# A hybrid decoder on one core: VectorE makes one of the indexer's four first weight rests, and each engine runs one program through all stages

## The chip, the core and the metric

One core of a Trainium2 chip runs the whole program. The metric is device microseconds of one execution. The engines are named TensorE (PE in the profile; its weight loads are PEld), VectorE (DVE), ScalarE (ACT), GpSimd (POOL) and SyncE (SP, which issues most transfers). Each runs a program of its own, in order, and they meet through semaphores.

## What is computed

Two layers over 512 rows of 1024 floats. Each layer has a mixer, a cross-attention into 256 memory rows, and 16 experts of which each row takes two. The mixer projects the normalised rows with one matrix, cut here to the part that matters:

```python
h = rms_norm(x, norm_mix[l])
z = h @ w_in[l]
(g_q, g_k, g_v, g_lr, g_r, d_q, d_k, d_v, i_q, i_k, i_w, c_u) = jnp.split(z, split_at, axis=-1)
...
dots = jnp.einsum('bthd,bsd->bths', qx, k_idx_f) * (IDX_DIM ** -0.5)
score = jnp.einsum('bths,bth->bts', jax.nn.relu(dots), wx)
_, sel = lax.top_k(score, topk)
...
mix = jnp.concatenate([o_gla, o_dsa, o_conv], axis=-1)
x = x + mix @ w_out[l]
x = x + memory_cross_attention(rms_norm(x, norm_x[l]), rms_norm(mem, norm_mem[l]), ...)
x = x + hierarchical_moe(rms_norm(x, norm_ffn[l]), ...)
```

The indexer's queries are i_q (512 columns), its keys i_k; with them each row selects 128 keys for the sparse attention.

## The kernel before

**Products in three passes.** A large product is made from fp32r operands: ScalarE copies an operand to its "head" (rounded), and another engine subtracts, giving the "rest". Each product of two operands is then three products: head by head, rest by head, head by rest (line 642). Narrow products, and those of the out projection, take fp32 operands as they are (lines 659, 1394).

**The head of a layer.** The transposed normalised rows hT are ready in two halves. ScalarE makes hT_head in two halves of four chunks (line 896), then the heads of the indexer's 512 columns in four quarters (line 902), and counts each on the semaphore heads_in: 1 and 2 for the rows, 3 to 6 for the quarters. VectorE makes hT_rest in two halves (line 1051), counted on sig_abs. GpSimd makes the four rests of the quarters (iq_rest, line 1222), counted on rests_in, and then the rests of four later chunks of weights (chunk_rest, line 1228). TensorE multiplies the 88 narrow columns first (line 659: keys of the indexer, low-rank gates, head weights), then the first quarter (split_project, lines 617 to 643), then the gates' products (line 733), then the other three quarters, then the dots (line 748). Quarter n goes to one of two banks by turns, and waits until ScalarE has emptied the quarter before the last (line 884). For the first quarter TensorE waits for the head and the rest of its weights, and for hT_rest by halves, ahead of chunks 0 and 4.

In the second layer hT_head lies where x lay, so ScalarE waits for the store of x (the semaphore s_kept, line 1885) before it.

**The stages and the meetings.** Each layer has two blocks (`with nc.Block()`, lines 554 and 1362): the mixer up to its gated output, and the rest, with the experts' loops. At the end of a block each engine finishes its instructions and all meet, with GpSimd counting; only then does the next block begin. There are four such ends: two inside the layers, one between them, one at the end of the program.

**The end of the mixer.** VectorE multiplies the three tiles of gated linear attention by their gates (line 1213, semaphore odone); ScalarE passes the two tiles of the convolution through Silu (line 1024). Meanwhile TensorE has begun the out projection: of the eight row and column halves the first three have their products with the attention's three tiles (line 845). SyncE waits for three transfers. The next block begins on TensorE with the other five chunks of the first half (line 1394, three gated tiles, then the two of the convolution), on ScalarE with the squares of the memory's rows (line 1579), and on SyncE with six loads for the cross-attention (from line 1365, into places where gates and masks lay).

Of the kernel before, what the change touches and what calls it, by code (L numbers as in the profile page):

```python
# [128 lines left out]
def program(nc, A, out):  # L129
    ctx = ExitStack()  # L130
    with ctx:
# [270 lines left out]

        for l in range(L):
# [150 lines left out]
            with nc.Block() as block:  # L554
                @block.sync
                def _(sp):

                    if l:
                        sp.sem_clear(numbers(moe_sems))
                    else:  # L560
                        for t in range(NT):
                            sp.dma_start(x[:, t, :], A["x"][0, P * t:P * t + P, :]).then_inc(s_xt[t], 16)
                        for n in range(NSLOT):
                            load_chunk(sp, l, n)
                        sp.dma_start(onehot, A["onehot"]).then_inc(s_tables, 16)
                        sp.dma_start(small[0:NB, 56:56 + AH], A["rel_bias"]).then_inc(s_tables, 16)
                        sp.dma_start(cmask[:, :], A["cmask"]).then_inc(s_tables, 16)
                    for n in range(NSLOT, len(CHUNKS)):
                        sp.wait_ge(sN["proj_done"], max(m for m, j in enumerate(JOBS) if j[0] == n - NSLOT) + 1)
                        load_chunk(sp, l, n)  # L570
                        if n == NSLOT and l == 0:
                            sp.wait_ge(s_line, 2)
                            sp.dma_start(bline.rearrange("(h j) -> h j", j=384), line).then_inc(s_toep, 16)
                            sp.wait_ge(s_toep, 16)
                            sp.dma_start(skew[0:P * AH * 384].rearrange("(p i) -> p i", p=P),
                                         bass.AP(tensor=bline.tensor, offset=0, ap=[[0, P], [1, AH * 384]])).then_inc(s_toep, 16)
                            sp.wait_ge(s_toep, 32)
                            sp.dma_start(bfar[:, :], A["rel_bias"][NB - 1:NB, :].to_broadcast([P, AH]))\
                              .then_inc(s_toep, 16)
                            sp.dma_start(toep[:, :, :], bass.AP(tensor=skew.tensor, offset=P - 1,  # L580
                                                                ap=[[AH * 384 - 1, P], [384, AH], [1, 2 * P]])).then_inc(s_toep, 16)
                    if l == 0:

                        for at in range((MINB - 1) * P, MAXB * P, S):
                            sp.dma_start(yrows[at:at + S, :], A["x"][0, :, :]).then_inc(s_zero, 16)
                    sp.dma_start(one_head, A["heads"].rearrange("p (n c) -> p n c", c=P)).then_inc(sN["wor_in"], 16)
                    sp.wait_ge(sN["proj_done"], BEFORE_STEPS)
                    for t in range(NT):
                        rows = xrows[P * t:P * t + P, :] if l else A["x"][0, P * t:P * t + P, :]
                        sp.dma_start(x[:, t, :], rows).then_inc(s_xt[t], 16)  # L590

                    w = A["w_out"][bass.ds(l, 1)].rearrange("o (c p) n -> p (o c) n", p=P)
                    sp.wait_ge(sN["proj_done"], done("gv"))
                    sp.dma_start(view(arena, SLOT, 4, D), w[:, GC:GC + 4, :]).then_inc(sN["wor_in"], 16)
                    sp.wait_ge(sN["proj_done"], done("o"))
                    sp.dma_start(view(arena, 0, GC, D), w[:, 0:GC, :]).then_inc(sN["wo_in"], 16)
                    sp.dma_start(wo[KD - 1], w[:, KD - 1, :]).then_inc(sN["wo_in"], 16)
                    sp.wait_ge(sN["proj_done"], NJ)
                    sp.dma_start(mem, A["mem"][0].rearrange("(n p) d -> p n d", p=P)).then_inc(sN["mem_in"], 16)
                    sp.wait_ge(sN["pv_done"], NS)  # L600
                    sp.dma_start(wckv, layer("w_ckv").rearrange("o (c p) n -> p (o c) n", p=P)).then_inc(sN["wckv_in"], 16)
                    if l == 0:
                        sp.wait_ge(s_zero, 32)
                    sp.wait_ge(sN["mem_in"], 16)
                    sp.wait_ge(sN["wo_in"], 32)
                    sp.wait_ge(sN["wckv_in"], 16)

                @block.tensor
                def _(pe):
                    if l == 0:  # L610
                        pe.wait_ge(s_const, 16)
                        for t in range(NT):
                            row_turned(pe, t)
                            idle_products(2)
                    pe.wait_ge(sN["rows_hT"], NT)
                    pe.wait_ge(sN["rows_hA"], NT)

                    def split_project(n):

                        chunk, col, width, kind, name, i = JOBS[n]  # L620
                        wl = w_rest[k_of(chunk)]
                        if chunk == 1:
                            wh = iq_head
                            pe.wait_ge(sN["heads_in"], 3 + i)
                            pe.wait_ge(sN["rests_in"], 1 + i)
                        else:
                            m = SPLIT.index(chunk)
                            wh = w_head[m % 2]
                            pe.wait_ge(sN["heads_in"], 7 + m)
                            pe.wait_ge(sN["rests_in"], 5 + m)  # L630
                        for c in range(KD):
                            if name == "iq" and i == 0 and c % 4 == 0:

                                pe.wait_ge(sN["sig_abs"], c // 4 + 1)
                            if kind == "T":
                                o, at = ps[n % 2][0:width, :], slice(col, col + width)
                                pairs = ((wh[:, c, at], hT_head[:, c, :]), (wl[:, c, at], hT_head[:, c, :]), (wh[:, c, at], hT_rest[:, c, :]))
                            else:
                                o, at, tile = ps[n % 2][:, 0:width], slice(col, col + width), slice(P * i, P * i + P)
                                pairs = ((hT_head[:, c, tile], wh[:, c, at]), (hT_head[:, c, tile], wl[:, c, at]), (hT_rest[:, c, tile], wh[:, c, at]))  # L640
                            for a, (lhs, rhs) in enumerate(pairs):
                                last = nc.tensor.matmul(o, lhs, rhs, start=(c == 0 and a == 0), stop=(c == KD - 1 and a == 2))  # L642
                        last.then_inc(sN["proj_done"], 1)

                    def project(n, chunks=range(KD)):
                        chunk, col, width, kind, name, i = JOBS[n]
                        k = chunk % NSLOT
                        first = JOBS.index(next(j for j in JOBS if j[0] == chunk))
                        if n == first and 0 in chunks:
                            pe.wait_ge(s_w[k], 16 * sum(len(CHUNKS[c]) for c in range(k, chunk + 1, NSLOT)))  # L650
                        if n >= 2 and 0 in chunks:
                            pe.wait_ge(sN["proj_out"], n - 1)
                        w = chunk_at(chunk)
                        if chunk == 1 or chunk in SPLIT:
                            split_project(n)
                            return
                        for c in chunks:
                            if kind == "T":
                                last = nc.tensor.matmul(ps[n % 2][0:width, :], w[:, c, col:col + width], hT[:, c, :],  # L659
                                                        start=(c == 0), stop=(c == KD - 1))  # L660
                            else:
                                last = nc.tensor.matmul(ps[n % 2][:, 0:width], hT[:, c, P * i:P * i + P],
                                                        w[:, c, col:col + width], start=(c == 0), stop=(c == KD - 1))
                        if KD - 1 in chunks:
                            last.then_inc(sN["proj_done"], 1)
# [58 lines left out]
                    for n in range(done("ik") + 1):  # L724
                        project(n)
# [1512 lines left out]
```

## Time and profile before

| what | value |
|---|---|
| three runs | 1593.9, 1594.17 and 1599.06 us; median 1594.17 |
| the profiled execution | 1596.4 us, of which the span from first to last instruction is 1594.6 |
| TensorE, weight loads beside it | busy 94% and 66% of the span |
| VectorE, ScalarE, GpSimd | 74%, 54%, 32% |
| DMA over the span | 312.73 MB, mean 196 GB/s |
| mean granted clock of TensorE | 0.968 |

The span has two halves that look alike, one for each layer: some 320 us of mixer, 170 us of cross-attention and routing, and 300 us of experts. In a row of a timeline the first number is the start, the second the duration, both in us; in brackets stands how long the engine was idle before, and what ended that. A busy engine is not one that bounds: what counts is which engine the others wait for at a given place.

### The profile page before, as it was taken

The numbers are of one execution on the slowest core, as the hardware profiler recorded it, in microseconds if no ns is written. First come the engines' busy times: TensorE is split into PE (matmuls) and PEld (weight loads), VectorE is DVE, ScalarE is ACT, GpSimd is POOL, SyncE is SP. The second block draws the span as 40 slices with busy tenths as digits, with TensorE's granted clock in tenths as the row PEclk, the third lists the DMA queues.
The fourth block names the chain that finished last, engine by engine and source line by source line (L and its number), as shares of the span: only waits on it lengthen the run. The fifth ranks groups of instructions, "written<-read, shape, count | busy, mean of one in ns | idle before, by whom it ended". The sixth has DMA issues, their size and how long they took to land. (4 is left out here: it accounts for less than half of the span.)

```text
span 1594.6 us, 20007 instructions
## 1 busy us (share of the span) xinstructions
PE 1499.0 (94%) x6614; PEld 1058.3 (66%) x6614; DVE 1185.7 (74%) x1744; ACT 855.5 (54%) x1244; POOL 507.8 (32%) x226
## 2 busy tenths in 40 slices
PE   7999999999899999999789998999998999999996
PEld 4786565545577888877556865655455778887773
DVE  3797599541369999999747966895414699999997
ACT  5642323531448787788475413235215477788881
POOL 3242123100003666553542421231000046554444
PEclk9999989999889999999899999899998899999998
DMA  6244201324018999999641530013140279999995
GB/s 219 86 106 157 93 1 53 122 66 158 1 67 283 396 398 399 398 399 399 212 166 41 126 124 1 12 42 132 55 158 1 106 280 399 399 398 399 399 400 195
DMA packets 151484, 312.73 MB, mean 196 GB/s; under 512 B 33158, under 2 KB 46380, under 8 KB 151228
## 3 DMA queue, kind: packets, MB, share of 16 engines
q1 hardware_dynamic: 140300, 271.39, 47.1%
q0 software_dynamic: 6624, 24.12, 4.0%
q10 hardware_dynamic: 4496, 16.40, 2.6%
q8 instruction: 36, 0.59, 0.2%
q14 instruction: 28, 0.23, 0.0%
HBM read 287.76 MB, written 29.50 MB: 199 GB/s over the span
## 5 line engine op out<-in xcount | busy, mean ns | idle before, releaser
L1903 POOL TENSOR_TENSOR rest_w_down<-arena,head_w_down 128x2048 fp32r<-128x2048 f32 x30 | 188.3, 6276 | 195.0 <-ACT head_w_down L1310 195.0
L1315 DVE TENSOR_TENSOR rest_w_down<-arena,head_w_down 128x2048 fp32r<-128x2048 f32 x30 | 150.5, 5017 | 14.8 <-ACT head_w_down L1310 14.8
L1315 DVE TENSOR_TENSOR rest_w_gate<-arena,head_w_gate 128x2048 fp32r<-128x2048 f32 x64 | 145.9, 2280 | 0.1
L1315 DVE TENSOR_TENSOR rest_w_up<-arena,head_w_up 128x2048 fp32r<-128x2048 f32 x64 | 143.5, 2283 | 0.3 <-ACT head_w_up L1310 0.3
L1310 ACT ACTIVATE head_w_gate<-arena 128x2048 fp32r<-128x2048 f32 x60 | 114.8, 1919 | 40.3 <-DMA arena<-in_w_gate 39.8
L1310 ACT ACTIVATE head_w_down<-arena 128x2048 fp32r<-128x2048 f32 x60 | 115.2, 1927 | 37.7 <-DMA arena<-in_w_down 37.3
L1310 ACT ACTIVATE head_w_up<-arena 128x2048 fp32r<-128x2048 f32 x64 | 121.8, 1944 | 9.0 <-DMA arena<-in_w_up 9.0
L1850 POOL DMA_INDIRECT xg<-hrows,slot_tok x2 | 5.1, 2544 | 378.1 <-DVE slot_tok L1841 378.1
L659 PE MATMUL ps<-hT,arena 128*128 128x512 f32 x224 | 108.6, 616 | 0.0
L1299 PE MATMUL ps<-head_w_gate,xg_head 128*128 128x512 f32 x256 | 104.7, 409 | 4.0 <-DVE xg_rest L1328 3.3
L1289 PE MATMUL ps<-head_w_down,he_head 128*128 128x512 f32 x240 | 99.3, 414 | 6.7 <-DVE rest_w_down L1315 4.1
L1125 DVE SCALAR_TENSOR_TENSOR mixr<-arena,cf,mixr 128x512 f32<-128x512 f32 x120 | 98.4, 820 | 4.2
L1301 PE MATMUL ps<-head_w_gate,xg_rest 128*128 128x512 f32 x256 | 100.9, 394 | 0.0
L1300 PE MATMUL ps<-rest_w_gate,xg_head 128*128 128x512 f32 x256 | 100.6, 393 | 0.0
L1299 PE MATMUL ps<-head_w_up,xg_head 128*128 128x512 f32 x256 | 99.8, 390 | 0.1
L1301 PE MATMUL ps<-head_w_up,xg_rest 128*128 128x512 f32 x256 | 99.6, 389 | 0.0
L1300 PE MATMUL ps<-rest_w_up,xg_head 128*128 128x512 f32 x256 | 99.6, 389 | 0.0
L1291 PE MATMUL ps<-head_w_down,he_rest 128*128 128x512 f32 x240 | 94.1, 392 | 0.0
L1290 PE MATMUL ps<-rest_w_down,he_head 128*128 128x512 f32 x240 | 93.6, 390 | 0.0
L642 PE MATMUL ps<-hT_head,w_rest 128*128 128x512 f32 x224 | 88.1, 393 | 0.0
L1896 POOL DMA_INDIRECT xg<-hrows,idx x28 | 76.4, 2728 | 21.1 <-POOL idx L1909 21.1
L1322 ACT ACTIVATE xg_head<-ps,cf 128x128 fp32r<-128x128 f32 x256 | 69.4, 379 | 24.4 <-PE ps L1560 16.4
(344 smaller groups left out, 3462.8 us busy)
## 6 DMA issues: line engine op xcount, KB each, us to landing
arena<-in_w_gate SPq DMA_DIRECT2D x64, 1024.0 KB, 10.3
arena<-in_w_up SPq DMA_DIRECT2D x64, 1024.0 KB, 11.3
arena<-in_w_down SPq DMA_DIRECT2D x64, 1024.0 KB, 10.6
arena<-in_w_in SPq DMA_DIRECT2D x10, 1536.0 KB, 6.8
yrows<-yb ACTq DMA_DIRECT2D x30, 512.0 KB, 6.3
arena<-in_w_in SPq DMA_DIRECT2D x4, 2048.0 KB, 8.1
x<-in_x SPq DMA_DIRECT2D x8, 512.0 KB, 14.2
arena<-in_w_in SPq DMA_DIRECT2D x16, 256.0 KB, 5.0
```

The costliest lines, as they stand in the source:

```text
L642: last = nc.tensor.matmul(o, lhs, rhs, start=(c == 0 and a == 0), stop=(c == KD - 1 and a == 2))
L659: last = nc.tensor.matmul(ps[n % 2][0:width, :], w[:, c, col:col + width], hT[:, c, :], start=(c == 0), stop=(c == KD - 1))
L1125: do(nc.vector.scalar_tensor_tensor(o, cin[:, i, j:j + S], convw[:, i, j:j + 1], o, ALU.mult, ALU.add))
L1289: nc.tensor.matmul(out, ah, bh, start=(c == 0), stop=False)
L1290: nc.tensor.matmul(out, ah, bl, start=False, stop=False)
L1291: last = nc.tensor.matmul(out, al, bh, start=False, stop=(c == n - 1))
L1299: nc.tensor.matmul(ps[q][:, :], xh[:, c, :], wh[q][:, c, :], start=(c == 0), stop=False)
L1300: nc.tensor.matmul(ps[q][:, :], xh[:, c, :], wl[q][:, c, :], start=False, stop=False)
L1301: last = nc.tensor.matmul(ps[q][:, :], xl[:, c, :], wh[q][:, c, :], start=False, stop=(c == KD - 1))
L1310: nc.scalar.activation(wh[q][:, part(q, j), :], raw[q][:, part(q, j), :], ACT.Copy).then_inc(s_head[q], 1)
L1315: nc.vector.tensor_tensor(wl[q][:, c, :], raw[q][:, c, :], wh[q][:, c, :].bitcast(F32), ALU.subtract).then_inc(s_split[q], 1)
L1903: nc.gpsimd.tensor_tensor(wl[2][:, c, :], raw[2][:, c, :], wh[2][:, c, :].bitcast(F32), ALU.subtract)\
```

## The change

Two things. VectorE takes over the rest of the indexer's first quarter from GpSimd, between the two halves of the rows' rest; the numbers that others wait for on sig_abs and rests_in move by one. And there is one block around both layers, so that the three meetings before the last are gone; what they kept in order is now said by waits of SyncE (for the gated tiles, the second sums of the convolution, the masks) and of TensorE (for each of five tiles of the first half), and the convolution's Silu is counted on gr_ready. SyncE's three waits at the end of the mixer are left out. The other lines of the diff only move to the left.

```diff
+        block = ctx.enter_context(nc.Block())
         for l in range(L):
...
-            with nc.Block() as block:
                 @block.sync
...
-                    sp.wait_ge(sN["mem_in"], 16)
-                    sp.wait_ge(sN["wo_in"], 32)
-                    sp.wait_ge(sN["wckv_in"], 16)
...
                         if chunk == 1:
                             wh = iq_head
                             pe.wait_ge(sN["heads_in"], 3 + i)
-                            pe.wait_ge(sN["rests_in"], 1 + i)
+                            if i:
+                                pe.wait_ge(sN["rests_in"], i)
                         else:
...
-                            pe.wait_ge(sN["rests_in"], 5 + m)
+                            pe.wait_ge(sN["rests_in"], 4 + m)
                         for c in range(KD):
                             if name == "iq" and i == 0 and c % 4 == 0:
-                                pe.wait_ge(sN["sig_abs"], c // 4 + 1)
+                                pe.wait_ge(sN["sig_abs"], 3 if c else 2)
...
                     for i in range(2):
                         act.wait_ge(sN["a_done"], i + 1)
-                        act.wait_ge(sN["sig_abs"], i + 3)
+                        act.wait_ge(sN["sig_abs"], i + 4)
...
                         act.wait_ge(sN["cnorm"], i + 1)
-                        do(nc.scalar.activation(mixr[:, 3 + i, :], ..., ACT.Silu, ...), wait=False)
+                        do(nc.scalar.activation(mixr[:, 3 + i, :], ..., ACT.Silu, ...), "gr_ready", wait=False)
...
-                    for k, c in enumerate((slice(0, 4), slice(4, KD))):
-                        dve.wait_ge(sN["heads_in"], k + 1)
+                    def rows_rests(c):
                         do(nc.vector.tensor_tensor(hT_rest[:, c, :], hT[:, c, :], hT_head[:, c, :].bitcast(F32), ALU.subtract), "sig_abs", wait=False)
+
+                    dve.wait_ge(sN["heads_in"], 1)
+                    rows_rests(slice(0, 4))
+                    dve.wait_ge(sN["heads_in"], 3)
+                    do(nc.vector.tensor_tensor(w_rest[1][:, :, 0:P], chunk_at(1)[:, :, 0:P], iq_head[:, :, 0:P].bitcast(F32), ALU.subtract), "sig_abs",
+                       wait=False)
+                    rows_rests(slice(4, KD))
...
-                    for i in range(4):
+                    for i in range(1, 4):
                         iq_rest(i)
...
-            with nc.Block() as block:
                 @block.sync
                 def _(sp):
+
+                    sp.wait_ge(sN["odone"], GC)
+                    sp.wait_ge(sN["conv_sums"], 2)
+                    sp.wait_ge(sN["bm_done"], NS)
                     sp.dma_start(wcq, ...).then_inc(sN["wc_in"], 16)
...
                         for c in order[3 if n < STARTED else 0:]:
+                            if n == 0:
+                                pe.wait_ge(sN["odone" if c < GC else "gr_ready"], c + 1 if c < GC else c - GC + 1)
                             a = mixg[:, c, P * t:P * t + P] if c < GC else mixr[:, c - GC, P * t:P * t + P]
```

## Rows read from the trace of the kernel before

**Rows 1.** TensorE's waits, 20 to 56 and 805 to 843 us: total, times, longest.

```profile
PE ps L642 <- POOL w_rest L1222: 1.3, 1, 1.3
PE ps L748 <- ACT mixg L884: 0.7, 1, 0.7
...
PE ps L642 <- POOL w_rest L1222: 2.6, 1, 2.6
```

**Rows 2.** Timeline of the first layer's head: start, duration, engine, line, what.

```profile
29.52 0.47 PE L642 MATMUL ps<-hT_head,iq_head 128*128 128x512 f32 x1 [1.31 <-POOL w_rest L1222]
...
24.23 1.04 ACT L902 ACTIVATE iq_head<-arena 128x1024 fp32r<-128x1024 f32 x1
...
24.77 2.29 DVE L1051 TENSOR_TENSOR hT_rest<-hT,hT_head 128x2048 fp32r<-128x2048 f32 x1
...
25.35 3.91 POOL L1222 TENSOR_TENSOR w_rest<-arena,iq_head 128x1024 fp32r<-128x1024 f32 x1 [24.94 <-ACT iq_head L902]
```

**Rows 3.** Two lines over the whole span: count, duration in ns min/median/max.

```profile
L1222 POOL TENSOR_TENSOR w_rest<-arena,iq_head x8: 2358/2391/3907, 25.4 to 821.1; 128x1024 fp32r<-128x1024 f32 x8
...
L2187 DVE TENSOR_TENSOR rest_w_gate<-arena,head_w_gate x4: 1208/3114/5034, 767.7 to 1567.0; 128x1024 fp32r<-128x1024 f32 x4
```

**Rows 4.** Timeline of the second layer's head.

```profile
806.98 7.07 PE L659 MATMUL ps<-hT,w_first 128*88 128x512 f32 x16 [0.46 <-PEq L1362]
816.66 0.47 PE L642 MATMUL ps<-hT_head,iq_head 128*128 128x512 f32 x1 [2.61 <-POOL w_rest L1222]
...
819.47 0.39 PE L642 MATMUL ps<-hT_head,iq_head 128*128 128x512 f32 x1
...
807.77 1.91 ACT L896 ACTIVATE hT_head<-hT 128x2048 fp32r<-128x2048 f32 x1 [1.79 <-DMA xrows<-x]
...
811.39 1.04 ACT L902 ACTIVATE iq_head<-arena 128x1024 fp32r<-128x1024 f32 x1
...
834.81 0.60 ACT L884 ACTIVATE mixg<-ps 128x512 f32<-128x512 f32 x1
...
812.51 3.90 POOL L1222 TENSOR_TENSOR w_rest<-arena,iq_head 128x1024 fp32r<-128x1024 f32 x1 [23.09 <-ACT iq_head L902]
```

**Rows 5.** Timeline at the first meeting; then line 554 over the span.

```profile
325.70 0.59 PE L845 MATMUL ps<-arena,mixr 128*128 128x512 f32 x1
...
327.79 2.81 PE L1394 MATMUL ps<-arena,mixg 128*128 128x512 f32 x6 [1.50 <-PEq L554]
...
325.82 1.42 DVE L1213 TENSOR_TENSOR mixg<-mixg,arena 128x512 f32<-128x512 f32 x2
...
326.24 0.80 ACT L1024 ACTIVATE mixr<-mixr,cf 128x512 f32<-128x512 f32 x1
...
327.76 0.37 SPq L1365 DMA_DIRECT2D arena<-in_w_cq  x1
...
L554 SPq DRAIN  x2: 7/7/7, 322.0 to 1114.5; - x2
...
  PE ps L1394: 3.0, 2
```

**Rows 6.** Two stretches: length, busy PE, PEld, DVE, ACT, POOL, clock, DMA, GB/s.

```profile
327.80:386.00 58.20, 58.20 (x181) 30.87 (x182) 17.91 (x30) 9.94 (x19) 0.00 (x0) 1.00 0.21 67
1120.70:1178.00 57.30, 57.30 (x177) 30.07 (x178) 17.92 (x30) 9.94 (x19) 0.00 (x0) 1.00 0.21 62
```

**Rows 7.** The same view of stretches at full and at half clock.

```profile
825.40:828.80 3.40, 3.40 (x9) 2.65 (x9) 0.00 (x0) 3.35 (x5) 3.08 (x1) 0.50 0.00 0
...
36.00:48.00 12.00, 12.00 (x52) 9.24 (x53) 7.00 (x8) 11.82 (x12) 7.12 (x2) 1.00 0.43 114
...
1211.20:1221.30 10.10, 8.84 (x45) 6.48 (x42) 4.85 (x7) 3.57 (x11) 0.00 (x0) 0.50 0.00 0
```

**Rows 8.** Timeline of VectorE and GpSimd in the experts' loop.

```profile
519.61 7.96 POOL L1903 TENSOR_TENSOR rest_w_down<-arena,head_w_down 128x2048 fp32r<-128x2048 f32 x1 [4.34 <-ACT head_w_down L1310]
...
518.60 4.48 DVE L1315 TENSOR_TENSOR rest_w_up<-arena,head_w_up 128x2048 fp32r<-128x2048 f32 x2
```

More of the change, by code:

```diff
@@ new lines, in _, with gather, rest, rows @@
+            @block.gpsimd
+            def _(gp):
+                def gather():
+                    gp.indirect_dma_start(out=xg[:, :], out_offset=None, in_=hrows,
+                                          in_offset=bass.IndirectOffsetOnAxis(ap=idx[:, :], axis=0)).then_inc(s_ga[l], 16)
+                def rest(n):
+                    gp.wait_ge(s_head[2], 2 * n)
+                    c = part(2, 0)
+                    nc.gpsimd.tensor_tensor(wl[2][:, c, :], raw[2][:, c, :], wh[2][:, c, :].bitcast(F32), ALU.subtract)\
+                      .then_inc(s_split[3], 1)
+                def rows(n, copied):
+                    gp.wait_ge(sN["x_free"], n - 1)
+                    gp.nop(nofuse=True)
+                    nc.gpsimd.tensor_copy(idx[:, :], slot_tok[:, bass.ds(n - 1, 1)]).then_inc(sN["idx"], 1)
+                    gp.wait_ge(sN["idx"], copied)
+                    gp.nop(nofuse=True)
+                    gather()
+                with gp.Fori(1, last_two_out(gp)) as k:
+                    rows(k + 2, k)
+                    rest(k)
+                last, second_last = block_count(gp), last_two_out(gp)
+                rest(second_last)
+                gp.wait_ge(s_head[2], 2 * last)
+                c = part(2, 0)
+                nc.gpsimd.tensor_tensor(last_rest[:, c, :], last_raw[:, c, :], last_head[:, c, :].bitcast(F32), ALU.subtract)\
+                  .then_inc(s_split[3], 1)
+                gp.wait_ge(s_ys, 16 * last)
+                gp.wait_ge(*split(2, 1, second_last))
+                gp.wait_ge(s_used[1], last)
+                gp.nop(nofuse=True)
+                for t in range(NT):
+                    gather_rows(gp, LOW, t)
+                    gather_rows(gp, HIGH, t)
@@ new lines, in _ @@
+                weights_rest(dve, 1, 1, 1)
+                gates_made(engine(dve, cm_))
+                gated(1)
+                before_gated(2)
+                h_rest(1)
+                weights_rest(dve, 2, 1, 1)
+                gated(2)
+                with dve.Fori(1, last_two_out(dve)) as k:
+                    before_gated(k + 2)
+                    outputs(k)
+                    h_rest(k + 1)
+                    weights_rest(dve, 2, 1, k + 1)
+                    gated(k + 2)
+                last = block_count(dve)
```

2692 lines of the change are left out of this document (1323 added, 1369 removed).

## The prediction

> **What bounds the kernel now.** I read the waits of TensorE first, then the timelines around the two places that the diff touches, then the stretches behind them, to see whether a gain there lasts.
>
> In the 36 us in which the first layer's indexer is projected TensorE stands still only twice: 1.3 us for GpSimd's first rest (line 1222) and 0.7 us for ScalarE's copy of the last quarter. In the second layer it waits 2.6 us for the same rest [rows 1]. In the timeline of the first layer the indexer's first quarter (line 642) starts at 29.52, 1.31 behind the end of the narrow product before it (line 659), so that one ended at 28.2. The head of its weights was made from 24.23 to 25.27; GpSimd took 3.91 us, to 29.26, for the rest of that head [rows 2]. Its usual time for such a piece is 2.39 us, the median of eight [rows 3]: the first was held up by VectorE's rest of the rows, 24.77 to 27.06, and ended 2.2 us behind that one. The second layer is alike, but its rows' heads start late, at 807.77, set by a transfer (the store of x); GpSimd works from 812.51 to 816.41 and TensorE starts the quarter at 816.66 [rows 4].
>
> The timeline at the end of the mixer shows the meeting: TensorE issues its last early product at 325.70, and the first one behind the meeting at 327.79, idle for 1.50 between them by the profile; the two meetings of this kind cost its line 1394 3.0. VectorE's third gated tile ended at 327.24, ScalarE's last Silu at 327.04 [rows 5]. Behind each, TensorE is busy for 58.2 of 58.2 us and 57.3 of 57.3 at full clock, so what starts it earlier moves all of that stretch [rows 6]. The experts' loads further on are released by the work before them, so they move with it.
>
> The bound is thus a chain handed from engine to engine, and each of the four places is on it. What a measurement of this kernel can tell from no change is about 0.3%, 4.8 us.
>
> **The change, part by part.** The sum is made against the profiled execution, 1596.4 us (span 1594.6). The median of the three runs, 1594.17, is 2.2 lower; I take the difference off the median.
>
> *First layer's head.* GpSimd loses one of four pieces, VectorE gets it, between its two halves of the rows' rest. VectorE's first half ends by 24.8; it then waits for the first head of the weights, 25.27. That wait is new, and queued behind it is the second half, which before started at 24.77 [rows 2]; TensorE alone waits for that one. The piece on VectorE is not in this trace. Nearest is its subtraction of as many floats (128x1024) at line 2187: 1.21 at the least, 5.03 at the most, with GpSimd in its way [rows 3]. I take 1.21, since GpSimd has nothing to do until the second head is ready, 1.04 later. So: piece 25.33 to 26.54, second half (2.29) to 28.8. TensorE is free at 28.2, with all that the first four chunks need. The last four need the second half; 12 products, 2.81 by the second layer (816.66 to 819.47 [rows 4]), bring it to 31.0, 2.2 later than needed. Gain 1.3, the whole idle time. At 5.03 it would be a loss of about 1.
>
> GpSimd's other pieces follow VectorE's second half, at 28.8, and end at 31.2, 33.6 and 36.0. TensorE wants the first of them after 24 products at the earliest, 5.6 from 28.2: 33.8. Nothing is charged; without that cover it would be 2.4 a piece.
>
> *Second layer's head.* Without the meeting TensorE's narrow product starts 0.46 earlier, at 806.52, and ends at about 813.5. The rows' heads can't start before 807.77, as the store of x releases them and not the meeting. First head of the weights done at 812.43, piece 812.49 to 813.70, TensorE at 813.85 instead of 816.66: 2.8 [rows 4]. The second half ends at 815.9; the products reach it at 816.7, with 0.8 to spare. At 5.03 for the piece: a loss of 1.
>
> Behind this wait the granted clock stood at half, 1.2 GHz, from 825.4 to 828.8, while TensorE was busy throughout [rows 7]: 3.4 us for 1.7 us of work. In the first layer, where it had waited 1.3 us and not 2.6, no such stretch follows: 36 to 48 is at full clock [rows 7]. With the wait down to 0.4 I expect it not to come: 1.7, less 0.3 for what is late next: the last quarter needs a bank that ScalarE empties (line 884 at 834.81 [rows 4]), and ScalarE's work before that moves by 2.8 only. So 1.4; bounds 0 and 1.7.
>
> *Two meetings in the middle of the layers.* TensorE can go on at 326.2, when its last early product is through. The first gated tile is there by 325.82; each further chunk (three take 2.81) finds its tile ready, at 326.5 and 327.24, and the two Silu tiles, the last at 327.04, come after them [rows 5]. So 1.5 each, 3.0 in all. Five waits are added to TensorE's queue, all met when it comes to them. No row prices a met wait alone; the first quarter's 12 products carry three or more within their 2.81, 0.23 each, so 0.1 bounds them together. SyncE gets three waits ahead of the cross-attention's loads; they are met at 327.24, against 327.76, when it issues them now. What it drops had been met by 322.0 [rows 5]. Queued behind are six loads, whose first user comes after those 58 us of products. Cost nothing; without that cover, what one load takes.
>
> *The meeting between the layers* is the 0.46 counted above. The one at the program's end stays.
>
> Sum: 1.3 + 2.8 + 1.4 + 3.0 = 8.5. From 1596.4 that is 1587.9, from the median **1585.7**.
>
> **Where a rule and the trace differ.** Between VectorE's piece and its second half GpSimd's second piece comes up, at about 26.3, while VectorE works. Who is next? In the experts' loop GpSimd's subtraction was issued at 519.61, within the first of two of VectorE's. Those two ran undisturbed, 518.60 to 523.08. GpSimd ended at 527.57, some 4.5 behind them [rows 8]: VectorE kept its turn, and I count on that. The Trainium skill, "SBUF — State Buffer", section "Who interferes with whom", says that issue order decides, and that who issues first has the shared pair of ports for the whole instruction. By that rule GpSimd would be next here, and the time about 1588, or 1598.5 and more if it kept on; the trace speaks against it.
>
> **The rivals.**
> 1. *Only the heads, or only the meetings, pay.* A wait takes the meeting's place, say TensorE's new ones, so 3.0 falls away: 1588.7. Or the heads' gain is lost before the dots, to VectorE's gates or ScalarE's copies, with 3.0 left: 1591.2. Against both: TensorE full behind the meetings [rows 6], and only 0.7 of waiting ahead of the dots [rows 1]. That a meeting stays at each stage's end belongs here: 1588.7.
> 2. *GpSimd takes its turn first, and keeps it.* What decides is whether VectorE's second half of the rows or GpSimd's second piece follows at 26.5 and at 813.7. If GpSimd keeps on as VectorE does, three pieces (7.2) go first: the second half runs from 33.7 to 36.0 and from 820.9 to 823.2. Before, TensorE passed that point 2.81 after its start, at 32.4 and 819.47 [rows 4]: 3.6 and 3.7 lost, 3.0 won at the meetings: 1598.5, and 1600.2 with a stretch at half clock in the first layer as well. Slower. For it: nothing shows that GpSimd's claim is treated here as in that loop. Against it: the rows of that loop.
> 3. *GpSimd takes one turn.* Second half 2.4 later: 0.2 lost of the first gain, 1.6 of the second, the half clock perhaps back: 1588.
>
> **How the numbers follow.** Forecast 0.75; rival 1 0.13; rival 2 0.06; rival 3 0.06. The forecast's own range is 1583 to 1588: the half clock may stay (plus 1.4), and a like stretch may come or go elsewhere; one of 10 us lay in the second cross-attention, TensorE busy for 8.8 of it [rows 7], and starts fall otherwise now. Range **1583 to 1591**: it takes in rivals 1 and 3 and leaves out rival 2 and the tails. Of the three runs one was at 1599.06, so a median can be off a little. Faster by over 0.3% means below 1589.4: the forecast nearly whole, half of rival 1, most of rival 3: 0.81. Within 0.3%: 0.12. Slower: 0.07.
>
> **What would show it.** In the profile after, in both layers line 642 starts within 0.6 us of the end of the narrow products; VectorE has a 128x1024 subtraction of about 1.2 between the two rests of the rows, and GpSimd's first piece ends about 2.4 behind the second; no half clock near 820; the products of line 1394 follow the early ones without a gap, both times. Wrong it is if the rows' second rest starts later than that piece ends (rivals 2 and 3), if TensorE stands at the tiles' new waits, or if these four are there and the span is still less than 6 shorter: then something behind swallowed it.

## The result, and the profile after the change

The changed kernel took 1583.28 us (median of five, 1580.42 to 1586.21) against 1594.17 (1593.90 to 1601.99): a ratio of 0.9926 [0.99, 0.9952], 11.8 us less by the ratio. 8.5 were forecast, and by the ratio the time, 1582.4, lies just below the range. The profiled execution took 1583.28, its span is 1581.3 against 1594.6.

The sizes must be read with this beside them: the same two kernels, measured twice more, gave 0.9951 [0.9933, 0.9969] and 0.9952 [0.9926, 0.9977], 7.8 and 7.7 less. Single executions lay between 1585.7 and 1603.3 before and between 1579.9 and 1594.4 after. A part of that spread is traced to its places further down.

**Waits of TensorE** in the two heads, after the change (us in all, times, longest); first layer, 20 to 58, then second layer, 800 to 843:

```profile
PE ps L746 <- ACT mixg L882: 0.7, 1, 0.7
PE ps L746 <- ACT scratch L935: 0.2, 1, 0.2
...
PE ps L640 <- DVE hT_rest L1049: 1.0, 1, 1.0
```

GpSimd's rest, 1.3 and 2.6 in [rows 1], is gone from both. In its place, in the second layer, stands VectorE's second rest of the rows.

**Timeline of both heads**, VectorE, GpSimd and TensorE (start, duration):

```profile
25.67 1.23 DVE L1054 TENSOR_TENSOR w_rest<-arena,iq_head 128x1024 fp32r<-128x1024 f32 x1 [0.45 <-ACT iq_head L900]
26.82 4.47 DVE L1049 TENSOR_TENSOR hT_rest<-hT,hT_head 128x2048 fp32r<-128x2048 f32 x1
26.67 9.19 POOL L1227 TENSOR_TENSOR w_rest<-arena,iq_head 128x1024 fp32r<-128x1024 f32 x3 [26.25 <-ACT iq_head L900]
28.01 0.80 PE L640 MATMUL ps<-hT_head,iq_head 128*128 128x512 f32 x1
...
804.96 3.71 ACT L894 ACTIVATE hT_head<-hT 128x2048 fp32r<-128x2048 f32 x2 [0.75 <-DMA xrows<-x]
809.65 1.23 DVE L1054 TENSOR_TENSOR w_rest<-arena,iq_head 128x1024 fp32r<-128x1024 f32 x1 [0.46 <-ACT iq_head L900]
810.79 4.50 DVE L1049 TENSOR_TENSOR hT_rest<-hT,hT_head 128x2048 fp32r<-128x2048 f32 x1
810.64 2.50 POOL L1227 TENSOR_TENSOR w_rest<-arena,iq_head 128x1024 fp32r<-128x1024 f32 x1 [24.43 <-ACT iq_head L900]
```

The piece costs what was taken for it, 1.23. But behind it the second rest lasts 4.47 and 4.50, where it took 2.29 in [rows 2]: GpSimd, issued 0.15 ahead of it, has the port first, for one piece, and VectorE is next (that GpSimd's piece is the cause is shown further down, under "Who has the port"). The profile has the second rest start at 26.82 all the same: its wait lies within its duration, with no idle time ahead of it. TensorE starts the first quarter at 28.01 behind the narrow product, with no idle time.

**The two meetings within the layers**, TensorE (answering to [rows 5]):

```profile
325.66 1.45 PE L843 MATMUL ps<-arena,mixr 128*128 128x512 f32 x3
326.95 1.45 PE L1404 MATMUL ps<-arena,mixg 128*128 128x512 f32 x3
...
1106.92 1.88 PE L843 MATMUL ps<-arena,mixr 128*128 128x512 f32 x4
1108.63 1.88 PE L1404 MATMUL ps<-arena,mixg 128*128 128x512 f32 x4
```

Line 1404 (1394 before) follows without a gap, both times. No new wait stands there.

**TensorE by stretches** of the first layer's head (us, busy, instructions, granted clock, DMA share, GB/s):

```profile
36.00:37.70 1.70, 1.70 (x9) 1.00 0.02 5
37.70:41.10 3.40, 3.40 (x9) 0.51 0.71 203
41.10:48.00 6.90, 6.90 (x32) 1.00 0.58 123
```

From 36 to 48 the clock was full in [rows 7]. Now 3.4 us of it are at 1.2 GHz with TensorE busy throughout.

**Where the 11 us went, place by place.** The table is worked out from the starts of TensorE's products in the timelines of several profiled executions: two of the kernel before, four of the changed one, and some of the experiments below. "Narrow" is the first narrow product of a layer's head, "dots" its first dot product, "early" the last early product ahead of a meeting, "late" the first one behind it.

```
us                             before          changed (4)              heads   meet.   GpSimd  stores  gap back
                               (2)                                      only    only    waits   ahead   (3)
1 narrow to dots, layer 1      34.2 34.2       34.5 34.5 34.6 34.5      34.5    34.2    34.1    34.2    33.5 33.5 33.5
2 dots to early, layer 1       270.4 268.7     270.5 268.8 270.3 273.9  273.9   273.8   273.9   274.0   270.4 268.8 270.4
3 early to late, each layer    2.09            0.43                     2.08    0.43    0.43    0.43    0.43
4 late to narrow of layer 2    479.2 479.2     477.6 477.8 477.1 477.1  479.2   478.7   477.9   477.2   477.1 478.1 477.4
5 narrow to dots, layer 2      36.3 38.2       33.3 35.0 34.2 36.0      33.8    37.8    33.3    32.1    33.6 32.4 33.1
6 dots to early, layer 2       275.3 275.3     270.3 270.3 273.8 268.7  273.7   268.7   273.7   275.4   270.4 273.7 268.7
7 late to the end, layer 2     473.9 473.8     472.6 473.2 474.0 472.8  471.6   472.4   473.5   473.8   474.1 473.9 473.6
span                           1594.6 1595.0   1581.3 1582.3 1586.1     1591.8  1586.6  1587.8  1588.0  1580.7 1582.3
                                               1584.3                                                   1577.9
```

Lines 2 and 6 hold the attention steps, which the diff does not touch. They take one of four values, near 268.7, 270.4, 273.8 and 275.4, and which one changes from execution to execution. Rows from the same steps of the second layer, 980 to 1014 in the changed kernel and as far in the work of the kernel before and of a third execution of the changed one (columns as above):

```profile
985.40:996.10 10.70, 6.74 (x36) 1.00 0.00 0
996.10:1009.70 13.60, 11.59 (x31) 0.50 0.00 0
1009.70:1024.40 14.70, 14.70 (x78) 1.00 0.01 2
...
980.20:983.20 3.00, 1.18 (x7) 1.00 0.00 0
983.20:993.40 10.20, 10.20 (x32) 0.50 0.00 1
993.40:1014.00 20.60, 20.60 (x106) 1.00 0.00 1
...
978.60:989.50 10.90, 6.46 (x35) 1.00 0.00 0
989.50:1003.20 13.70, 12.16 (x33) 0.50 0.01 2
1003.20:1017.50 14.30, 14.29 (x75) 1.00 0.00 1
```

Before (38.7 from first to last product) TensorE has 4.0 us of slack at full clock, 10.70 less 6.74, and is at half clock where the work is dense. In the first execution after (33.7) the slow stretch begins 7.5 us earlier in the work and takes that slack. In the third (38.9) it lies as before. That is 5.0 of the 13.3 between the two profiled spans, in steps that no line of the change touches.

### The profile page after: what moved, and what is told of

Read it like the earlier page. It is cut to its first block, busy times and chain, and to the rows that moved or that the text cites. A ratio compares the mean times of both kernels' runs of the same rounds, so it can differ in the third digit from the quotient of the medians.

```text
span 1581.3 us, 19972 instructions
## 1 busy us (share of the span) xinstructions
PE 1494.8 (95%) x6614; PEld 1054.2 (67%) x6614; DVE 1194.4 (76%) x1746; ACT 854.2 (54%) x1244; POOL 512.6 (32%) x224
## 4 chain that ended last, share of the span: by engine, by line
PE 48%; DVE 26%; DMA 13%; issue 7%; ACT 4%; DVEq 1%; POOL 1%; POOLq 0%; SPq 0%; ACTq 0%
PE ps L640 11%; DMA arena<-in_w_down 7%; PE ps L1404 6%; DVE rest_w_down L1320 6%; PE ps L657 6%; DMA arena<-in_w_gate 4%; DVE rest_w_up L1320 4%; DVE rest_w_gate L1320 3%; DVE xg_rest L1333 3%; PE ps L719 3%; DVE mixr L1130 2%; PE ps L660 2%; PE ps L746 2%; PE ps L1447 2%; PE ps L1496 2%
## 5 line engine op out<-in xcount | busy, mean ns | idle before, releaser
L1913 POOL TENSOR_TENSOR rest_w_down<-arena,head_w_down 128x2048 fp32r<-128x2048 f32 x30 | 195.5, 6518 | 186.9 <-ACT head_w_down L1315 186.9
L1315 ACT ACTIVATE head_w_down<-arena 128x2048 fp32r<-128x2048 f32 x60 | 115.0, 1927 | 37.5 <-DMA arena<-in_w_down 37.3
```

Source lines behind the costliest of these rows:

```text
L1315: nc.scalar.activation(wh[q][:, part(q, j), :], raw[q][:, part(q, j), :], ACT.Copy).then_inc(s_head[q], 1)
L1913: nc.gpsimd.tensor_tensor(wl[2][:, c, :], raw[2][:, c, :], wh[2][:, c, :].bitcast(F32), ALU.subtract)\
```

## The experiments

**Parts.** The first kernel has VectorE's piece with the four blocks kept; the second has one program per engine and the four pieces on GpSimd (its edit, against the changed kernel, without the counts that move back):

```diff
-                dve.wait_ge(sN["heads_in"], 3)
-                do(nc.vector.tensor_tensor(w_rest[1][:, :, 0:P], ...), "sig_abs", wait=False)
+                dve.wait_ge(sN["heads_in"], 2)
                 rows_rests(slice(4, KD))
...
-                for i in range(1, 4):
+                for i in range(4):
                     iq_rest(i)
```

> The kernel before with VectorE's piece alone; the four blocks and their meetings stay. Theory A (places): the first layer's head gains 0.9 by the end of its first quarter and the second layer's about 1.2, since GpSimd takes one turn on the port in each and VectorE's second rest of the rows is again near 4.5 instead of 2.3; nothing at the meetings: 1591 to 1592. Theory B (clock): on top of that the time moves by up to 5 either way, with where the stretches at half clock fall in the second layer's attention steps. Theory C (the single program itself makes the second layer's attention steps 5 shorter): that part is missing here, and these steps last as long as before.

> The changed kernel with all four pieces back on GpSimd and the two rests of the rows one behind the other; one program per engine stays. Theory A: 1.7 at each meeting within the layers and about 1.2 between the layers, nothing in the heads: about 4.5 below the kernel before, 1589 to 1590. Theory C: the second layer's attention steps are 5 shorter as well: 1584 to 1585, wherever the half clock falls. Theory B: they are shorter only if the long stretch at half clock falls on other steps than in the kernel before.

Measured: heads alone 0.9977 [0.9961, 0.9993], 3.7 less; meetings alone 0.9968 [0.9948, 0.9988], 5.1 less. Both agree with theory A (2.1 by its terms for the heads, about 4.5 for the meetings) within their intervals, and so does their sum, 8.8, with the 7.8 of both together. Line 3 of the table shows each part where it belongs. Theory C falls: without meetings line 6 takes 268.7 here and 275.4 with the stores ahead. What is left is theory B, the clock.

**Repeats.**

> The changed kernel again, unaltered. If the stretches at half clock are set by the order of the work, they fall within 1 us of where they fell (37.7, 201.6, 983.2 and so on) and the segments take the same times; if they are set by something outside the kernel, they fall elsewhere and the second layer's attention steps change by some us with them. Time about 1583.

> The changed kernel once more, for its time. If the sum by places is right (8.5 forecast; 1.2 of the first layer's head given back to the half clock, 3.4 at the meetings, 1.4 to 3.8 in the second layer's head), the ratio is again near 0.995, 7 to 9 below the kernel before. If the first measurement (0.9926, some 11.8) is what the change gives, it is 1583 again.

> The kernel before, unaltered, once more. If the long stretches at half clock are set by the order of its work, the stretch from 980 to 1014 takes 38.7 again; if they fall as they like, it may take 33.7 there and 5 more elsewhere, and the first layer's head may show one. The segments without them, heads and meetings, repeat to 0.1.

> The changed kernel a third time. Heads and meetings repeat to 0.1 except for the second layer's head, where ScalarE's wait for the store of x may be anything from 0 to 2.4; the half clock behind the first layer's first quarter comes again (1.6), and the long stretches fall as they like.

The two timed ones gave 0.9951 and 0.9952, as the sum by places says. The order of the work alone does not set the stretches at half clock: lines 2 and 6 repeat in one execution and change in another. (The kernel before showed 275.3 twice in line 6; that it must is not shown, since the kernel with heads only, which keeps its order there, took 273.7. All three profiled executions with four blocks took 273.7 or more there, and of the 17 with one program seven took 273.6 or more. So the single program does not rule out a long value; whether it makes one rarer is not shown.) The first layer's half clock came again in all four profiled executions of the changed kernel.

**Who has the port.** First GpSimd was made to wait:

```diff
+                gp.wait_ge(sN["sig_abs"], 3)
                 for i in range(1, 4):
                     iq_rest(i)
```

> The changed kernel, with GpSimd waiting for VectorE's second rest of the rows before its first piece. If the port's hand-over is what made that rest 4.47 and 4.50, it is 2.29 in both layers now, TensorE no longer waits 1.0 for it in the second layer's first quarter, and the first quarter ends 0.6 earlier in the first layer and 1.0 in the second; GpSimd's pieces end some 0.5 later, still ahead of the quarters that read them. Time about 1.6 below the changed kernel by places, 1581 to 1582, if the clock's stretches fall alike. Rival: something else stretches that rest (ScalarE's reading of the same tiles): still near 4.5, and no gain.

VectorE's rests of the rows, by tile (min/median/max in ns), in the changed kernel and here:

```profile
L1049 DVE TENSOR_TENSOR hT_rest<-hT,hT_head x4: 2291/3384/4496, 22.9 to 810.8; 128x2048 fp32r<-128x2048 f32 x4
...
L1049 DVE TENSOR_TENSOR hT_rest<-hT,hT_head x4: 2281/2288/2293, 21.8 to 814.6; 128x2048 fp32r<-128x2048 f32 x4
```

So the 2.2 are GpSimd's piece ahead of VectorE's rest, and not ScalarE's reading, the rival. The time, 0.9963 [0.994, 0.9986], is no lower than the changed kernel's: what was won by places is less than what the clock and the store of x (below) move from one execution to the next.

Why was VectorE's turn not kept, as it was in the experts' loop [rows 8]? Four kernels asked: the loop's subtractions in another order of elements on VectorE, then on GpSimd; a wait put on the second rest; and the second rest cut in two. The edits are in this order; GpSimd's, which is like VectorE's, and the counts that the last one moves are left out.

```diff
+                turned = lambda v: v.rearrange("p c (a b) -> p a c b", b=P)
-                nc.vector.tensor_tensor(wl[q][:, c, :], raw[q][:, c, :], ...
+                nc.vector.tensor_tensor(turned(wl[q][:, c, :]), turned(raw[q][:, c, :]), ...
...
+                dve.wait_ge(sN["heads_in"], 2)
                 rows_rests(slice(4, KD))
...
-                rows_rests(slice(4, KD))
+                rows_rests(slice(4, 6))
+                rows_rests(slice(6, KD))
```

> The changed kernel; in the experts' loop VectorE's subtractions run over the same elements in another order, in runs of 128 that do not lie behind one another, as those of its piece in the head do. In the loop VectorE kept its turn through two or three subtractions while GpSimd stood ready; in the heads GpSimd got in between two of them. Theory P (what decides is whether VectorE's elements lie in one run): GpSimd now gets in after the first subtraction that was under way when it was issued, so that its own takes at most 2.3 + 4.5 = 6.8 and the next of VectorE's near 6.8 instead of 2.28. Theory Q (something else): GpSimd's still take up to 8.4 and VectorE's of a pair stay at 2.28 each.

> The changed kernel with GpSimd's subtraction in the experts' loop in runs of 128, VectorE's as they were. Theory R (GpSimd's own order of elements decides whether it gets in, since its pieces in the head have runs of 128 too): as theory P says, GpSimd's at most 6.8 and VectorE's next one near 6.8. Theory Q: unchanged, GpSimd's up to 8.4 and VectorE's pairs at 2.28 each.

> The changed kernel with one wait more on VectorE, ahead of its second rest of the rows, for something long there, as the subtractions of the loop have (each waits for its own weights' head). Theory S (an instruction that carries a wait of its own is next, one without is not): the second rest takes 2.29 in both layers. Theory Q (something else lets GpSimd in): still near 4.5.

> The changed kernel with VectorE's second rest of the rows in two instructions of 128x1024. Theory V (VectorE keeps the port between two instructions of one form and loses it where the form changes, as from its piece to the rows): GpSimd gets in ahead of the first of the two, 2.4 + 1.2 = 3.6 or so, and not between them, 1.2 for the second. Theory W (in the heads the two engines take turns, one instruction each): the second takes 3.6 as well, and the rest ends some 2.4 later than in the changed kernel; TensorE waits for it.

In both turned loops GpSimd's subtraction still took up to 8.4 and VectorE's pairs 2.28 each, and with the wait the second rest still took 4.49: theories P, R and S fall. The rest in two halves, by tile, with the line that waits for it, and GpSimd's three pieces as a group (busy, mean ns):

```profile
L1049 DVE TENSOR_TENSOR hT_rest<-hT,hT_head x3: 2291/3389/3409, 22.9 to 30.1; 128x1024 fp32r<-128x1024 f32 x2, 128x2048 fp32r<-128x2048 f32 x1
...
  PE ps L640: 2.3, 1
...
L1228 POOL TENSOR_TENSOR w_rest<-arena,iq_head 128x1024 fp32r<-128x1024 f32 x3 | 9.1, 3063 | 26.2 <-ACT iq_head L900 26.2
```

Each half takes 3.4, about 1.2 of its own and 2.2 for a piece of GpSimd's: theory W, the engines take turns here, one instruction each. (The first layer's head is 3.8 longer with it, and the second's 4 to 7, by the first dots, with one more stretch at half clock in the first and one or two more in the second: that is what a second turn would have cost.) Last, the loop with VectorE's subtractions cut in the same way:

```diff
+                for h in (slice(c.start, (c.start + c.stop) // 2), slice((c.start + c.stop) // 2, c.stop)):
+                    last = nc.vector.tensor_tensor(wl[q][:, h, :], raw[q][:, h, :], ...)
+                last.then_inc(s_split[q], 1)
```

> The changed kernel with VectorE's subtractions in the experts' loop each in two instructions of 128x1024, where they were 128x2048. It settles what of the loop's rows carried over: Theory L (an instruction of 128x1024 hands the port over at its end, one of 128x2048 behind another does not): GpSimd now gets in after the half that was under way, at most 1.2 + 4.5 = 5.7, and VectorE's next half takes near 5.6. Theory Q: GpSimd's still take up to 8.4, and VectorE's halves in a row stay at 1.15 to 1.2.

Timeline, VectorE and GpSimd:

```profile
521.25 4.62 DVE L1321 TENSOR_TENSOR rest_w_up<-arena,head_w_up 128x1024 fp32r<-128x1024 f32 x4
525.79 0.68 DVE L2136 COPY yb<-ps 128x512 f32<-128x512 f32 x1
526.39 0.68 DVE L2124 TENSOR_TENSOR he_rest<-ps,he_head 128x512 fp32r<-128x512 f32 x1
526.99 5.59 DVE L1321 TENSOR_TENSOR rest_w_down<-arena,head_w_down 128x1024 fp32r<-128x1024 f32 x2
...
521.86 8.50 POOL L1915 TENSOR_TENSOR rest_w_down<-arena,head_w_down 128x2048 fp32r<-128x2048 f32 x1 [5.15 <-ACT head_w_down L1315]
```

GpSimd is issued in the first of four halves, and all four run at 1.16 each. It ends 4.5 behind the last of them, 4.5 being its own time; by these times it gets in where VectorE comes to operations that read a PSUM bank (ps in the rows). Theory L falls as well: in the loop VectorE keeps its turn with instructions of half the length too. What tells the two places apart stays open. The loop of this kernel is much slower (1608.88, one execution), which was not looked into.

**The store of x.** In the second layer ScalarE can make the rows' heads only when four stores have landed. Its wait for them was 1.8 and 2.1 before, 0.8, 1.1, 1.6 and 2.0 in the four executions after, and 2.3 with GpSimd waiting; there TensorE stood 1.0 for the piece. Two kernels, both with GpSimd waiting as well, moved the transfers. The first holds back the load that is issued behind the stores:

```diff
+                    sp.wait_ge(s_kept, 16 * NT)
                     load_chunk(sp, l + 1, 2)
```

> The kernel in which GpSimd waits for VectorE's second rest, and SyncE's third load for the second layer (1.5 MB) goes out only when the four stores of x have landed. There, ScalarE waited 2.34 for the last store before it could make the rows' heads, and TensorE then 0.99 for VectorE's piece. Theory: that load takes bandwidth from the last store; with it behind, the store lands some 2 to 3.6 earlier, ScalarE's wait is 0, TensorE starts the second layer's first quarter right behind the narrow product, and the time is 1 to 2 below that kernel. Rival: the load ahead of the stores (2 MB) or the stores themselves set it: ScalarE still waits 1 to 2, no gain.

Still 1.6: the rival. By the trace the load ahead of them (2 MB) landed at 802.67 and the stores at 803.97, 805.23, 806.48 and 807.70, in the order of the queue. So they were put ahead of that load:

```diff
-                    sp.wait_ge(s_yg[2 * NT - 1], 16 * (l + 1))
-                    load_chunk(sp, l + 1, 1)
                     for t in range(NT):
                         sp.wait_ge(s_add, summed(l, LAST, t))
                         sp.dma_start(xrows[P * t:P * t + P, :], x[:, t, :]).then_inc(s_kept, 16)
+                    sp.wait_ge(s_yg[2 * NT - 1], 16 * (l + 1))
+                    load_chunk(sp, l + 1, 1)
```

> The kernel in which GpSimd waits for VectorE's second rest, with SyncE's four stores of x issued ahead of the second layer's second load (2 MB) instead of behind it. In store_first the four stores landed 1.25 apart right behind that load, in the order of the queue, whatever came after them. Theory: ahead of it they land 2 to 3 after they are issued, before ScalarE's last copy of the turned rows; ScalarE's wait for the store, 0 to 2.4 so far, is gone, TensorE does not wait for VectorE's piece, and from the narrow product's start to the end of the second layer's first quarter it takes 11.7 (14.5 before, 12.2 to 14.6 with the change); time 1 to 2 below that kernel. Rival: the load, now last, is late for the weights' heads, and ScalarE waits for it instead: no gain.

Waits of TensorE here, second layer's head:

```profile
PE ps L746 <- ACT mixg L882: 0.7, 1, 0.7
PE ps L400 <- DVE scratch L2195: 0.7, 1, 0.7
PE ps L746 <- ACT scratch L935: 0.2, 1, 0.2
```

No wait for the store, for the piece or for the rest is left, and line 5 is the shortest of all, 32.1. The times do not show it: 0.995 [0.9929, 0.9971] for the first, 0.9969 [0.995, 0.9988] for this one, whose lines 2 and 6 are both at their long values in the profile.

**The half clock behind the first quarter.** In the first layer it came in 12 of the 13 executions in which TensorE no longer stood still ahead of the quarter and nothing was added to its work (not in the one with the wait on VectorE), beginning between 34.2 and 38.2, and in neither the two of the kernel before nor the one with meetings only. In the one execution without it line 1 took 32.9: 1.6 below the changed kernel, which is what the stretch costs, and 1.3 below the kernel before, which is what the forecast had for this head. One kernel (the first of the two with moved transfers) had two idle products put ahead of the narrow products of 6, 16 and 24 rows that follow the quarter; another (on top of GpSimd's wait) put the standstill back in the first layer:

```diff
+                idle_products(2)
                 for i in range(2):
                     nc.tensor.matmul(ps[6 + i][:, :], wa2[:, i, :], lrT, ...)
...
-                            pe.wait_ge(sN["sig_abs"], 3 if c else 2)
+                            pe.wait_ge(sN["sig_abs"], 3 if c or l == 0 else 2)
```

> The kernel store_first with two idle products of 512 columns in TensorE's queue ahead of the indexer's narrow products (6, 16 and 24 rows) in both layers. They cost 0.5 to 0.9 a layer. Theory: the half clock that followed the first layer's first quarter in all four executions of kernels with VectorE's piece (1.6 each) comes from those narrow products, and does not come here: 0.7 to 1.1 below store_first in the first layer. Rival: it comes from what went before, or falls where it falls: still there, and the time 1 to 2 above store_first.

> The kernel in which GpSimd waits for VectorE's second rest, where TensorE in the first layer starts its first quarter only when that second rest is there too: it stands still for 1.1 at that place again, as it did for 1.3 before the change. Theory G (the half clock behind the quarter, 1.6 in nine of ten executions without that standstill, in none of three with it, depends on the standstill): no half clock there, and from the narrow product's start to the dots it takes no longer than with the stretch (31.0). Rival: it comes all the same, and that part takes 32.1.

> The same kernel a second time, since one execution alone could miss the stretch by chance (one in ten did): theory G has none here either.

> The kernel in which GpSimd waits for VectorE's second rest and TensorE, in the first layer, for it too, now timed. By its two profiles it has 1.3 less half clock in the first layer's head for a standstill of 1.25 that costs nothing at the quarter's end, and VectorE's second rest at 2.29: from the narrow product's start to the dots 31.4 against 32.4 in the changed kernel and 32.0 before. By places it is 1 to 2.5 below the changed kernel: 1583 to 1586. Rival: the two single times, 1582.6 and 1584.3, were good by chance; then it is 1587, as the changed kernel.

With the idle products the stretch is gone from the first layer's head in the one execution profiled, but they cost 1.9 there, so that line 1 is 34.5 beside 34.2 without them; the time is 0.9961 [0.9935, 0.9986]. With the standstill, its wait and the clock behind it:

```profile
PE ps L640 <- DVE hT_rest L1049: 0.7, 1, 0.7
...
36.00:48.00 12.00, 12.00 (x54) 1.00 0.55 147
```

TensorE starts the quarter 1.25 later (7.7 behind the narrow product's start instead of 6.5) and runs through it in 5.3 instead of 5.65 (with GpSimd's wait alone; there the quarter's first product starts beside the end of the narrow one and takes 0.3 more) or 6.0 (the changed kernel). So the quarter ends 0.9 later than with GpSimd's wait alone and 0.6 later than in the changed kernel, but the 1.6 do not come in any of three executions. Line 1 is 33.5, 1.0 below the changed kernel. Timed: 0.9946 [0.9929, 0.9963], the lowest ratio of those taken after the first measurement, yet not told apart from the changed kernel's 0.9951.

## Why the prediction was right or wrong

*The two meetings* (3.0): right, 1.66 each, and 0.08 more up to the transposes behind; the new waits cost nothing that shows.

*VectorE's piece* (1.21, between 1.21 and 5.03): 1.23. *The port*: wrong, and this is the step that failed in the reasoning. "VectorE kept its turn, and I count on that" was carried over from [rows 8], and so GpSimd's turn stood at nothing in the sum. In the heads GpSimd, issued 0.15 ahead of the second rest, went first, and the engines took turns: 2.2 more on that rest. By the Trainium skill ("SBUF — State Buffer", section "Who interferes with whom") issue order decides; the trace of the heads agrees with that rule (GpSimd, 0.15 ahead, went first), that of the loop does not (three further halves of VectorE's ran at 1.16 each while GpSimd, issued before them, stood for 4.0), also with its instructions changed three ways. It was rival 3, given 0.06, at nearly its price: it was to lose 0.2 and 1.6. In the first layer the quarter came out 0.65 longer (6.0 against 5.3), but only 0.35 of that is the turn (5.65 with GpSimd waiting); the rest is its first product, 0.80 where it took 0.47, which now starts beside the end of the narrow one. In the second layer the turn cost 1.3 to 1.7 (6.9 to 7.0 against 5.3, or against 5.65 in the one execution without a standstill ahead of the quarter). The sign set for it, a second rest that starts later, did not show as such, since the profile puts the wait into the duration.

*First layer's head* (1.3): the quarter started 1.9 sooner and ended 1.25 sooner, so the size was right up to there even with the port's turn, and then it was lost. The forecast took it that a shorter standstill means less half clock, from one stretch in the second layer. In the first layer the opposite held: half clock came when the standstill went, and cost 1.6. Net 0.4 slower (line 1). Rival 1 had a loss ahead of the dots, but by engines, not by the clock.

*Second layer's head* (2.8 + 1.4, 0.46 of it ahead of the narrow product): line 5 fell by 2.7 on the mean, 37.3 to 34.6 (one of the two executions before had a second stretch at half clock there; against the other, 36.3, it is 1.7). From the narrow product's start to the quarter's it took 6.5 to 7.6 where it had taken 9.7 and 10.0, with the store's landing; the turn gave back 1.3 to 1.7; the half clock at its end was gone in two executions of four (19.9 against 21.3 from the quarter's end to the dots, the forecast's 1.4). That the rows' heads wait for the store was right. That it lands no sooner was wrong: counted from the first layer's late product, the heads began at 478.0 to 478.7 where they had begun at 480.0 and 480.2.

*Not foreseen*: line 4, 1.7 shorter with 0.46 foreseen, and line 7, 0.6 shorter on the mean. Neither part alone shows line 4 whole (0.0 and 0.5). It was not settled.

*The sum.* By the means of lines 1, 3, 4, 5 and 7 (two executions against four): +0.4 - 3.3 - 1.7 - 2.7 - 0.6 = -8.0 (rounded terms), beside 8.5 forecast and 7.8 and 7.7 in the repeats. That the size came out right is luck in part: the two heads fell 1.7 and 1.1 short of the forecast, and lines 4 and 7 gave 1.3 and 0.6 that were not in it. *The range* was wrong, and this put the time outside it: its term for half clock that comes or goes was 1.4, while lines 2 and 6 move by up to 5.3 and 6.7 from one execution to another, 5.0 and 5.1 within the changed kernel alone. So the median of five, 1583.28, lay 5.1 and 3.7 below the medians of ten and twelve further executions of the same kernel (1588.43 and 1586.97, where the kernel before stood at 1595.12 and 1595.96, 1.0 and 1.8 up), with the forecast between them; the first measurement's interval reaches to 0.9952, which is where the repeats lie. The three times shown of before, 5 apart, were the sign of it that the range left out.

## What to carry to other kernels

Take a profiled difference apart by places before a cause is given to it: here 5 of 13 us lay in steps that no line of the change touches, and showed as such only when the same kernel was profiled again. When a wait of TensorE goes, look at the granted clock behind it, not only at the wait; a standstill that ends the quarter 0.6 later can be the better choice where 1.6 at half clock would follow without it. A wait at a shared port can lie within an instruction's duration: compare it with the same instruction undisturbed. Two engines on one port are best kept apart by a wait, not by a guess at whose turn it is.

## What the runs showed of the hardware that was not expected

Half clock (1.2 GHz) without a standstill ahead of it: 3.4 us at 0.51 from 37.7, with no wait of TensorE in the profile from 20 up to there, behind narrow products of 6, 16 and 24 rows; in 12 of 13 executions without the standstill, in none of six with it (two before, one with meetings only, three with it put back). What in the work brings it on was not shown.

The shared port: turns of one instruction each in the heads (3.4 for halves of 1.2), and kept by VectorE over three further instructions in the experts' loop (1.16 each with GpSimd waiting 4.0 us).

On one queue of SyncE four stores of 512 KB landed about 1.25 us apart right behind a load of 2 MB that was issued ahead of them, 7.3 to 9.9 us after their issue; issued ahead of the load they landed 2.6 to 5.0 us after it.
